# The second expert's marks and list ahead of the first two weight subtractions on VectorE

## The diff under test

In `Experts.dve`, VectorE's list of work, the two calls for the second expert's marks and list stand ahead of the loop over the first two pieces (`FIRST` is 2) instead of behind it. No operation, buffer or wait is added or taken away; the orders of the other engines are as they were.

```diff
@@ -2856,10 +2856,10 @@
         w.wait_ge(self.g2_in, 1)
         self.dve_mark(w, 0)
         self.dve_pick(w, 0)
+        self.dve_mark(w, 1)
+        self.dve_pick(w, 1)
         for m in range(self.FIRST):
             self.dve_piece(w, m)
-        self.dve_mark(w, 1)
-        self.dve_pick(w, 1)
         self.dve_turn(w, 0)
         for m in range(self.FIRST, self.EARLY):
             self.dve_piece(w, m)
```

## The program it belongs to

```python
def expert_choice_moe(h, w_router, w_gate, w_up, w_down):
    B, S, D = h.shape
    cap = CAPACITY_FACTOR * S // N_EXPERTS
    aff = jax.nn.softmax(jnp.einsum('bsd,de->bse', h, w_router).astype(jnp.float32), axis=-1)
    g, idx = lax.top_k(aff.transpose(0, 2, 1), cap)
    xin = jax.vmap(lambda hb, ib: hb[ib])(h, idx)
    a = jnp.einsum('becd,edf->becf', xin, w_gate)
    u = jnp.einsum('becd,edf->becf', xin, w_up)
    y = jnp.einsum('becf,efd->becd', jax.nn.silu(a) * u, w_down)
    y = y * g[..., None].astype(y.dtype)
    return jax.vmap(lambda yb, ib: jnp.zeros((S, D), yb.dtype)
                    .at[ib.reshape(-1)].add(yb.reshape(-1, D)))(y, idx)
```

## Where the time went without the edit

| | before |
|---|---|
| time, median of 3 runs | 3481.75 us (3478.84 to 3482.96) |
| profiled execution, its time | 3476.0 us |
| its span | 3474.1 us |
| TensorE busy | 3276.9 us (94%) |
| VectorE busy | 1812.8 us (52%) |
| ScalarE busy | 1335.5 us (38%) |
| GpSimd busy | 980.6 us (28%) |
| mean granted TensorE clock | 0.968 |

### One profiled run, no edit

One profiled execution on the slowest core, in us unless ns is written; L12 is line 12 of the kernel. 1 busy time (PEld: TensorE's weight loads), 2 busy tenths in 40 slices (PEclk: granted clock), 3 DMA queues, 4 the chain that ended last, 5 costly groups with the idle time before them and its releaser, 6 DMA issues.

```text
span 3474.1 us, 55870 instructions
## 1 busy us (share of the span) xinstructions
PE 3276.9 (94%) x21813; PEld 2760.6 (79%) x21814; DVE 1812.8 (52%) x4048; ACT 1335.5 (38%) x2937; POOL 980.6 (28%) x998
## 2 busy tenths in 40 slices
PE   8999999998999979899998999749999999999997
PEld 6877888776777758689855678649999999999997
DVE  3331233315888878622228943375555655555542
ACT  5112411115888822234316822213433334333431
POOL 4236422663211114333202233302212221122121
PEclk9999999998999989999999999859999999999999
DMA  6325423435444277332221133326666666666663
GB/s 186 94 85 178 120 84 94 149 104 162 135 133 132 79 249 253 125 126 74 91 73 47 47 116 122 124 85 216 197 211 208 213 212 206 206 212 206 213 209 88
DMA packets 430693, 509.33 MB, mean 147 GB/s; under 512 B 32860, under 2 KB 355260, under 8 KB 428510
## 3 DMA queue, kind: packets, MB, share of 16 engines
q1 hardware_dynamic: 416318, 452.79, 40.3%
q0 software_dynamic: 12928, 52.43, 5.7%
q10 hardware_dynamic: 1184, 0.53, 0.1%
HBM read 404.39 MB, written 101.28 MB: 146 GB/s over the span
## 4 chain that ended last, share of the span: by engine, by line
PE 85%; DVE 9%; DMA 2%; issue 2%; POOL 1%; ACT 1%; SPq 1%; POOLq 0%; DVEq 0%; ACTq 0%
PE bank L171 22%; PE bank L173 22%; PE bank L172 22%; PE bank L1002 3%; PE bank L974 3%; PE bank L985 3%; PE bank L2052 2%; DVE w_s L2351 2%; PE bank L1010 1%; DVE w_s L2364 1%; PE bank L2483 1%; PE bank L2780 1%; DVE hit L2904 1%; PE bank L444 1%; DVE w_st L2355 1%
## 5 line engine op out<-in xcount | busy, mean ns | idle before, releaser
L171 PE MATMUL bank<-w_hi,hT_hi 128*128 128x512 f32 x768 | 312.3, 407 | 4.9 <-DVE w_lo L594 4.4
L173 PE MATMUL bank<-w_hi,hT_lo 128*128 128x512 f32 x768 | 304.0, 396 | 0.0
L172 PE MATMUL bank<-w_lo,hT_hi 128*128 128x512 f32 x768 | 303.7, 395 | 0.0
L1035 ACT ACTIVATE probs<-scores,rows 128x256 f32<-128x256 f32 (+1 forms) x576 | 258.7, 451 | 71.1 <-DVE rows L1076 68.2
L2825 ACT ACTIVATE e_sil<-bank 128x256 f32<-128x256 f32 x128 | 49.2, 384 | 494.1 <-PE bank L173 494.1
L1076 DVE CUSTOM_DVE_ANT_0 scores<-bank,band 128x256 f32<-128x256 f32 (+1 forms) x576 | 176.9, 362 | 39.1 <-PE bank L974 38.7
L2872 DVE TENSOR_TENSOR e_hid<-e_sil,bank 128x256 f32<-128x256 f32 x128 | 53.3, 416 | 267.6 <-ACT e_sil L2825 267.6
L3043 POOL DMA_INDIRECT out<-e_y,idx x32 | 51.1, 1596 | 474.3 <-DVE e_y L3008 469.4
L171 PEld LDWEIGHTS bank<-w_hi,hT_hi 128*128 128x128 f32 x768 | 145.2, 189 | 43.8 <-issue 12.9
L3021 POOL CAST e_hh<-e_hid 128x256 fp32r<-128x256 f32 x128 | 53.5, 418 | 423.1 <-DVE e_hid L2872 423.1
L173 PEld LDWEIGHTS bank<-w_hi,hT_lo 128*128 128x128 f32 x768 | 145.0, 189 | 34.2
(11 more groups left out here) (367 smaller groups left out, 10298.3 us busy)
## 6 DMA issues: line engine op xcount, KB each, us to landing
e_raw<-in_w_gate SPq DMA_DIRECT2D x64, 1024.0 KB, 5.2
e_raw<-in_w_up SPq DMA_DIRECT2D x64, 1024.0 KB, 5.8
e_raw<-in_w_down SPq DMA_DIRECT2D x64, 1024.0 KB, 5.3
w_raw<-in_w_in SPq DMA_DIRECT2D x48, 512.0 KB, 4.0
w_ada<-in_w_ada SPq DMA_DIRECT2D x48, 512.0 KB
s_o<-rows SPq DMA_DIRECT2D x288, 66.0 KB, 1.9
o_in<-s_o SPq DMA_DIRECT2D x48, 396.0 KB, 4.5
s_qkT<-qkT SPq DMA_DIRECT2D x48, 256.0 KB, 2.3
```

What stands on the lines that cost most here:

```text
L171: pe.matmul(out, left.hi, right.hi, start=start, stop=False)
L172: pe.matmul(out, left.hi, right.lo, start=False, stop=False)
L173: return pe.matmul(out, left.lo, right.hi, start=False, stop=stop)
L1035: end = w.e.activation(pr[:, h, lo:], sc[:, h, lo:], ACT.Exp, bias=row[:, P + h:P + h + 1], scale=-1.0, accum_out=row[:, P + 2 + h:P + 3 + h])
```

## A guess before measuring

The prediction took the chain of waits through piece 4's load to TensorE's first hidden product as the bound, with delay passing to the end. Late release +4.2 less overlap 1.7 gave +2.5 us: 3484.2 us, range 3480.5 to 3488.0.

## Timing with the edit

The edit hardly moved the run time (+0.15%).

| | before | changed |
|---|---|---|
| time, median of 20 runs each | 3478.57 us (3474.48 to 3483.29) | 3483.89 us (3478.30 to 3489.92) |
| ratio | | 1.0015, 95% interval 1.0009 to 1.0021 |
| span of the profiled execution | 3474.1 us | 3481.0 us |
| first comparison with the final threshold (L2925) | 2291.91 us | 2294.02 us |
| first product of the first expert | 2324.84 us | 2331.38 us |

The kernel is 5.3 us slower, by the interval 3.1 to 7.3 us (the ratio less one, times 3478.57). The ratio's interval reaches 1.0021, so it does not quite shut out a change of more than 0.2%. The two profiled executions differ by 6.9 us, in three parts: 2.1 us ahead of L2925, where the code is the same (six more executions of variants alike up to that point put that line anywhere from 2292.66 to 2297.47 us), 4.4 us between L2925 and the first product, and 0.4 us behind it.

The account below looks back on a forecast made before the run.

Parts of the forecast that it names:

- Slower within 0.2%: Whole kernel: predicted 3484.2 us, +2.5 us; chance 0.92 of a time within 0.2%.
- the path named: Before TensorE's first hidden product: VectorE's subtractions of pieces 0 and 1, piece 4's flight, ScalarE's rounding, first expert's turn.
- The late release, +4.2 us: Start of expert stage: second expert's marks and list precede both raw-buffer releases, so pieces 3 and 4 are fetched 4.2 us later.
- Given back by overlap, -1.7 us: Piece 4's flight: second expert's gathers start before piece 3 is asked for, so it takes 6.8 us instead of 8.42.
- The way to 3491 us: Strongest way to slower by over 0.2%: overlap gives nothing back and TensorE's full clock comes later; about 3491 us, chance 0.06.
- a clock that rises 10 us later (+5 us): TensorE idles longer before its products at clock 0.50, gets the full clock some 10 us later, costing half of that.

## Afterwards

### Why the prediction was right

**Slower within 0.2%, and by the path named: right.** Moving the second expert's marks and list ahead of the two subtractions makes the kernel 5.3 us slower (ratio 1.0015, 1.0009 to 1.0021), from 3478.57 to 3483.89 us; the forecast was 2.5 us slower. The main cause is the late release of two raw buffers: the load of piece 4 may start only when VectorE has subtracted piece 1, which is now 4.3 us later, and ScalarE rounds piece 4 before it turns the first expert's rows. The first product comes 4.4 us later, measured from the end of the threshold search (37.36 against 32.93 us), and the time behind that product hardly changed (1149.6 against 1149.3 us), so the delay shows at the end. The 5.3 us of the medians and the 4.4 us of the stretch agree within the interval of 3.1 to 7.3 us. That this path carries the cost was tested: with pieces 3 and 4 loaded into other, free buffers, which need no release, the same new order is not slower at all but 1.5 us shorter in that stretch (27.38 against 28.86 us), and the two kernels take 3471.74 and 3473.67 us.

**How near the number came is luck.** The forecast of 3484.2 us lies 0.3 us from the 3483.89 us measured because two errors cancel. It was counted from the first median of the kernel before, 3481.75 us over 3 executions; over 20 that kernel takes 3478.57 us, 3.2 us less. And the cost was put 2.8 us too low. Counted from 3478.57 us, the same sum gives 3481.1 us, still inside the stated range of 3480.5 to 3488.0 us.

**The late release, +4.2 us: right.** It measured 4.3 us, the length of the second expert's marks and list. Moving the marks alone delayed the release by about 3.3 us, but the stretch still took 37.20 us, since the flight lengthened.

**Given back by overlap, -1.7 us: this is the term that failed.** The prediction said that the second expert's gathers would start before piece 3 is asked for, so that piece 4's flight, the time from asking for it to its arrival, would fall from 8.42 to 6.8 us. It measured 8.52 us: nothing was given back, and with that the stretch grew by 4.4 us and not by 2.5. Two things were missed.

- The gathers did not get ahead. The issue of the first of the two began 2.2 us before piece 3 was asked for and ended 0.8 us after; the second was issued behind that. Their issue by GpSimd took 3.01 and 1.89 us beside VectorE's subtractions, against 0.94 us each where VectorE was idle. The same slowing was already in the kernel before, in the first expert's gathers (2.58 and 1.75 us), rows that the prediction did not use. The Trainium skill, GPSIMD Engine Reference, section Specifications, says that GpSimd shares its SBUF interfaces with VectorE and contends with VectorE instructions that have two SBUF inputs; the traces agree, 0.94 us alone and up to 3.01 us beside a subtraction of two SBUF tiles. That the slow issue cost time is not shown, see below.
- Piece 4 already shared its flight with a gather, the first expert's (1.05 MB). The new order let that one go by and put the second expert's 1.05 MB in its place. With the second gather held back until piece 4 has been rounded, the flight falls to 5.86 us in the new order and the stretch to 34.69 us; in the old order the same hold changes almost nothing (flight 8.30 us, stretch 32.81 us). So there are 2.4 us to be had in the new order, because the first gather has gone by, but the second gather takes them. The Trainium skill, DMA: Bandwidth & Descriptors, section Queues, rings and completion order, says that each DMA engine takes packets from the queues in turn; the flights of 8.30 and 8.52 us with 1.05 MB of gathers beside the weights and of 5.86 us with none agree with it, the 8.26 us told below do not fit.

**The way to 3491 us, half right.** It had nothing given back by overlap (+4.2 us) and a clock that rises 10 us later (+5 us). The first came true. The second did not happen: the granted clock over the first 12.16 us of products was 0.76 of full against 0.77.

**What stays open.** Issuing both gathers of the second expert before VectorE begins the subtractions restores the 0.94 us issues and delays the releases by another 2.4 us, but in the one execution profiled the flight stays at 8.26 us with no gather in it, and the kernel takes 3485.05 us. So a quicker issue alone was not seen to give time back, and what held the weights to 236 GB/s there was not found. Of the profiled pair's 6.9 us, 2.1 lie ahead of the changed code and move from run to run, and 0.4 us behind the first product are not explained.

The stretches are one execution each, and steps of 2 us are too small for the whole times to confirm: with the second gather held back the new order took 3481.58 us and the old one 3479.72 us, 3.5 us (0 to 7.0) and 1.1 us (-2.4 to 4.2) above the kernel before. The time behind the first product was not the same there either, 1147.2 and 1147.1 us against 1149.3 us; a clock of 0.81 and 0.86 of full over the first 12.16 us of products, against 0.77, makes up 0.5 and 1.1 us of that.

### What to carry to other kernels

Where an operation on one engine releases a buffer that a transfer waits for, and the transfer's arrival is on the path, work put ahead of the release can cost its full length, as the 4.2 us of marks and list did here; find such releases by following the chain back through the transfer to the wait of the queue that issued it. Before counting on an overlap to give time back, list by queue what moves during the flight: a transfer that is moved out of one place can land in the next one's. And when both orders have a fault, look for the wait itself: with loads that wait for no release, 3478.04 us fell to 3471.74 us, and the order that had cost 4.4 us was 1.5 us shorter from the search's end to the first product.

### What the runs showed of the hardware

- The issue of an indirect gather by GpSimd took 0.94 us beside an idle VectorE, 0.95 to 1.17 us beside bf16 marks (one SBUF tile and a scalar) and 1.75 to 3.01 us beside f32 subtractions of two SBUF tiles. Beside the turn's f32 subtractions, which read one PSUM bank and one SBUF tile, it took 0.94 us too (second gather held back, 2326.20 and 2327.45 us). All ten stretched issues, in five traces, ended 0.8 to 1.0 us after the end of the subtraction that ran when they began; the first issue of each pair ended while the next subtraction was running.
- A load of 1 MB behind another took 5.86 us with no gather beside it in one kernel and 8.26 us in another, also without one: 1.79 MB moved in the one flight and 1.95 MB in the other, at 306 and 236 GB/s.
- The granted TensorE clock can rise at the end of a short piece of work and be gone before the next. In the changed kernel it rose from 0.50 to 1.00 of full at about 2320.1 us, in the last of 16 transposes that had kept the engine busy for 3.6 us, stayed at 1.00 over 2321 to 2323 us with the engine idle, and was 0.50 from 2324 us until after the products had begun at 2331.38 us. With pieces 3 and 4 in free buffers and the new order it rose at about 2323.3 us, again in the last transposes; the products began 1.4 us after them and ran at 1.00 over their first 12 us. In the old order with free buffers they also began 1.4 us after the transposes, but the clock had not risen, and they ran at 0.50 until about 2326.2 us, 0.84 over their first 12 us. From the first product to the end of the span the two took 1145.3 and 1147.0 us.
